# Gate columns and q/k norms moved into the input stage's groups, and retention with two heads on the two row halves of the array

**Trace summary.** One profiled execution on the slowest core, in us unless ns is written; L12 is line 12 of the kernel. 1 busy time (PEld: TensorE's weight loads), 2 busy tenths in 40 slices (PEclk: granted clock), 3 DMA queues, 4 the chain that ended last, 5 costly groups with the idle time before them and its releaser, 6 DMA issues.

```text
span 3084.5 us, 50659 instructions
## 1 busy us (share of the span) xinstructions
PE 2943.6 (95%) x20003; PEld 2820.9 (91%) x20003; DVE 1692.1 (55%) x2602; ACT 869.4 (28%) x1185; POOL 393.9 (13%) x321
## 2 busy tenths in 40 slices
PE   5999999999898889999999999999997999999998
PEld 3999999998568789999999999999995779999998
DVE  4697876353335554688777645352635766332325
ACT  4212124222211112521212521212522655312123
POOL 2000003000022342300000300000300553000002
PEclk8999999997778988999999999999997999999999
DMA  7454553222000000435544433332320003232222
GB/s 241 126 161 152 148 150 124 82 68 77 1 11 1 0 0 8 148 125 167 160 136 136 123 99 106 96 95 82 123 83 18 1 2 110 69 84 80 69 81 102
DMA packets 331880, 281.17 MB, mean 91 GB/s; under 512 B 9836, under 2 KB 292584, under 8 KB 331752
## 3 DMA queue, kind: packets, MB, share of 16 engines
q1 hardware_dynamic: 331752, 279.42, 29.7%
HBM read 275.72 MB, written 3.67 MB: 91 GB/s over the span
## 4 chain that ended last, share of the span: by engine, by line
PE 83%; DVE 6%; issue 4%; ACT 2%; POOL 2%; DVEq 0%; POOLq 0%; ACTq 0%
PE ps L316 66%; PE ps L1398 2%; PE ps L1410 2%; PE ps L820 2%; PE ps L1408 2%; PE ps L1751 1%; PE ps L1764 1%; PE ps L1175 1%; POOL sq_acc L471 1%; PE ps L847 1%; PE ps L1159 1%; DVE w_lo L297 1%; PE ps L1741 1%; PE ps L1011 1%; POOL h_raw L511 1%
## 5 line engine op out<-in xcount | busy, mean ns | idle before, releaser
L316 PE MATMUL ps<-h_hi,w_hi 128*128 128x320 f32 x3712 | 1152.0, 310 | 13.7 <-DVE h_lo L538 4.9
L316 PE MATMUL ps<-h_hi,w_lo 128*128 128x320 f32 x3712 | 1148.8, 309 | 0.0
L316 PE MATMUL ps<-h_lo,w_hi 128*128 128x320 f32 x3712 | 1148.7, 309 | 0.0
L316 PEld LDWEIGHTS ps<-h_hi,w_hi 128*128 128x128 f32 x3712 | 698.6, 188 | 17.1 <-issue 10.6
L316 PEld LDWEIGHTS ps<-h_lo,w_hi 128*128 128x128 f32 x3712 | 698.6, 188 | 0.2
L316 PEld LDWEIGHTS ps<-h_hi,w_lo 128*128 128x128 f32 x3712 | 698.4, 188 | 0.0
L290 ACT CAST w_hi<-w_raw 128x2048 fp32r<-128x2048 f32 x188 | 357.7, 1903 | 640.4 <-PE ps L316 614.2
L297 DVE TENSOR_TENSOR w_lo<-w_raw,w_hi 128x2048 fp32r<-128x2048 f32 x188 | 432.1, 2298 | 127.4 <-ACT w_hi L290 127.4
L316 PE MATMUL ps<-hid_hi,w_hi 128*128 128x320 f32 x1408 | 437.0, 310 | 0.0
L316 PE MATMUL ps<-hid_hi,w_lo 128*128 128x320 f32 x1408 | 435.1, 309 | 0.0
L316 PE MATMUL ps<-hid_lo,w_hi 128*128 128x320 f32 x1408 | 435.0, 309 | 0.0
(11 more groups left out here) (243 smaller groups left out, 2860.2 us busy)
## 6 DMA issues: line engine op xcount, KB each, us to landing
w_raw<-in_ffn_w_in_dram SPq DMA_DIRECT2D x176, 512.0 KB, 5.3
mod_raw<-in_mod_w_dram SPq DMA_DIRECT2D x64, 1024.0 KB, 5.2
w_raw<-in_ffn_w_out_dram SPq DMA_DIRECT2D x96, 512.0 KB, 4.4
w_raw<-in_even_w_in_dram SPq DMA_DIRECT2D x28, 512.0 KB, 4.2
w_raw<-in_ffn_w_out_dram SPq DMA_DIRECT2D x32, 384.0 KB, 5.4
mod_first<-in_mod_w_dram SPq DMA_DIRECT2D x4, 2048.0 KB, 18.9
w_raw<-in_even_w_out_dram SPq DMA_DIRECT2D x16, 512.0 KB, 4.3
w_raw<-in_odd_w_out_dram SPq DMA_DIRECT2D x16, 512.0 KB, 4.4
```

The costliest lines, as they stand in the source:

```text
L316: mm = nc.tensor.matmul(ps[:, 4 * s + 2 * n + b, 0:HALF], w[s][:, k, cols], v[:, k, b * HALF:(b + 1) * HALF], start=(first and k == 0), st ...
```

**Old kernel.**

| what | value |
|---|---|
| median of 3 runs | 3081.78 us (3073.76 to 3086.42) |
| the profiled execution: time, span | 3086.27 us, 3084.5 us |
| PE busy | 2943.6 us, 95% of the span |
| DVE, ACT, POOL busy | 1692.1 us (55%), 869.4 us (28%), 393.9 us (13%) |
| mean granted TensorE clock | 0.954 of 2.4 GHz |
| input stage of the even mixer | 548 to 732.1 us |
| gate columns to the start of the delta rule | 732.1 to 881.3 us |

**Computes.**

```
def even_mixer(h, w_in, w_out, decay_logit, ret_norm_w, conv_w, a_log, dt_bias, gdn_norm_w, s0_ret, s0_gdn):
    rq, rk, rv, rg, gq, gk, gv, gg, ga, gb = _split(h @ w_in, EVEN_SPLITS)
    rk_h = heads(rk, RET_HEADS) * RET_DK ** -0.5
    log_gamma = jax.nn.log_sigmoid(decay_logit.astype(jnp.float32))
    o_f, sr_f = chunk_decay_linear_attn(rq_h, rk_h, rv_h, g_f, s0_ret[:, 0])
    o_b, sr_b = chunk_decay_linear_attn(flip(rq_h), flip(rk_h), flip(rv_h), g_b, s0_ret[:, 1])
    qkv = jax.nn.silu(short_conv(jnp.concatenate([gq, gk, gv], axis=-1), conv_w))
    q = l2norm(heads(cq, GDN_HEADS)) * GDN_DK ** -0.5
    k = l2norm(heads(ck, GDN_HEADS))
    g = -jnp.exp(a_log.astype(jnp.float32)) * jax.nn.softplus(ga + dt_bias.astype(jnp.float32))
    beta = jax.nn.sigmoid(gb).transpose(2, 0, 3, 1)
    od_f, sg_f = chunk_gated_delta_rule(q, k, v, g[0], beta[0], s0_gdn[:, 0])
```

**Modification.** Gate columns: the 16 columns' high and low parts become one stationary operand of 32 columns, and the tokens move past it (32 matmuls of 320 columns, in group 4). ACT copies the 32 rows out, five small products add high and low and turn them (group 5), and DVE and ACT work out the decays beside groups 5 to 7. The norms: ACT squares q (in groups 8, 9) and k (11, 12) by halves of the tokens, four heads' sums go to four strips of 32 output partitions (`pe_qk_sums`), one root and one reciprocal serve four heads, and the spread uses 32 rows of the array a head (`pe_qk_spread`, groups 10, 11, 13 and one after the last). A piece of PE's work stands ahead of chunk 3 of a group (`between`) after a wait for the group before to be evicted, or ahead of chunk 6 (`later`). All groups on PE and those from 4 on DVE and ACT are unrolled. Retention runs two heads at once: their scores on rows 0 to 63 and 64 to 127, each with banks of its own; all four strips have a place, and ACT evicts the second head. The tables are loaded after the last group.

```
             for k in range(kn):
+                if between is not None and k == 3:
+                    pe.wait_ge(group_out, g)
+                    between(pe)
+                if later is not None and k == 6:
+                    later(pe)
...
+                    if r in freed:
+                        pe.wait_ge(*freed[r])
+                    pe_group(pe, GROUPS[name] + 2 * i + s, s, KT, h_hi, h_lo, between=between.get(r), later=later.get(r))
...
-            sp.wait_ge(ab_mm, 1)
+            sp.wait_ge(group_mm, GROUPS["even_in"] + 14)
             sp.dma_start(dist[:, :, :], ins["c_dist"]).then_inc(ret_in, 16)
...
+                        if isinstance(r, int) and r == 5:
+                            dve_gates_raw(dve)
+                        if isinstance(r, int) and r == 7:
+                            dve_gates_sums(dve)
+                        if isinstance(r, int) and r in (9, 12):
+                            dve_qk_rec(dve, 0 if r == 9 else 1)
+                        if isinstance(r, int) and r in (10, 11, 13):
+                            dve_qk_scale(dve, (10, 11, 13).index(r))
...
+                        if isinstance(r, int) and r in (8, 11):
+                            act_qk_squares(act, 0 if r == 8 else 1, 0)
+                        if isinstance(r, int) and r in (9, 12):
+                            act_qk_squares(act, 0 if r == 9 else 1, 1)
+                            act_qk_root(act, 0 if r == 9 else 1)
                         act_split(act, g0 + r + 2, s)
...
+                for j in range(4):
+                    nc.tensor.matmul(ps[32 * j:32 * j + 32, qk_bank(n) + b, 0:HALF], ones[:, 0:32],
+                                     qk_sq[j][:, :], start=True, stop=True).then_inc(tn_sq_mm, 1)
...
+                    mm = nc.tensor.matmul(ps[:, 4 * s + 2 * k + b, 0:HALF], rep4[32 * j:32 * j + 32, 0:1].to_broadcast([32, P]),
+                                          qk_r[32 * j:32 * j + 32, b * HALF:(b + 1) * HALF], start=True, stop=True)
...
+                if h == 1:
+                    act.wait_ge(sr_mm, 1)
+                    for k in range(2):
+                        nc.scalar.copy(sro[:, 4 * k:4 * k + 4, :].rearrange("p h n -> p (h n)"),
+                                       ps[64 * k:64 * k + RDK, 7, :]).then_inc(sr_out, 1)
...
+                for s in range(2):
+                    q = slice(64 * s, 64 * s + 64)
+                    nc.tensor.matmul(ps[:, score_bank(s, m), 0:c1 - c0], proj[q, RK0 + p, i * P:(i + 1) * P],
+                                     proj[q, RQ0 + p, c0:c1], start=True, stop=True).then_inc(sc_mm, 1)
...
+                    else:
+                        pe.wait_ge(sr_out, 2)
...
-            pe_ab(pe)
-            pe_cum(pe)
-            pe_tnorm_sums(pe, "gdn_qk")
-            pe_tnorm_spread(pe, "gdn_qk", 2)
-            pe.wait_ge(tn_out, 8)
+                         between={4: pe_ab, 5: pe_ab_turn, 7: pe_cum, 9: pe_qk_sums(0, 0), 10: lambda pe: pe_qk_spread(pe, 0),
+                                  11: lambda pe: pe_qk_spread(pe, 1), 12: pe_qk_sums(1, 0), 13: lambda pe: pe_qk_spread(pe, 2)},
+                         later={9: pe_qk_sums(0, 1), 12: pe_qk_sums(1, 1)},
+            pe.wait_ge(group_out, GROUPS["even_in"] + 14)
+            pe_qk_spread(pe, 3)
```

More of the change, by code:

```diff
@@ L318, in pe_half_step, with pe_group @@
             return mm
-        def pe_group(pe, g, s, kn, hi, lo, ready=None, mod=None, after_mod=None, halves=(0, 1)):
+        def pe_group(pe, g, s, kn, hi, lo, ready=None, mod=None, after_mod=None, halves=(0, 1), between=None, later=None):
             pe_group_free(pe, g)
@@ L755, in act_linear, with pe_linear_in @@
                 act_late_half(act, *NEXT[name], GROUPS[name] + groups)
-        def pe_linear_in(pe, name, groups, a):
+        def pe_linear_in(pe, name, groups, a, static=1, freed={}, between={}, later={}):
             def body(i):
@@ new lines, in pe_qk_sums, with sums, qk_bank, act_qk_root @@
+        def pe_qk_sums(n, b):
+            def sums(pe):
+                pe.wait_ge(tn_sq, 8 * n + 4 * b + 4)
+                for j in range(4):
+                    nc.tensor.matmul(ps[32 * j:32 * j + 32, qk_bank(n) + b, 0:HALF], ones[:, 0:32],
+                                     qk_sq[j][:, :], start=True, stop=True).then_inc(tn_sq_mm, 1)
+            return sums
+        def qk_bank(n):
+            return (0, 4)[n]
+        def act_qk_root(act, n):
+            act.wait_ge(tn_sq_mm, 8 * n + 8)
+            nc.scalar.activation(qk_r[:, :].rearrange("p (b n) -> p b n", b=2), ps[:, qk_bank(n):qk_bank(n) + 2, 0:HALF],
+                                 ACT.Sqrt, bias=eps[:, :]).then_inc(tn_sd, 1)
@@ L1004, in pe_ab @@
         def pe_ab(pe):
             pe.wait_ge(ab_lo_ready, 1)
-            pe.wait_ge(group_out, GROUPS["even_in"] + 14)
+            for k in range(KT):
+                for b in range(2):
+                    for v in (h_hi, h_lo):
+                        mm = nc.tensor.matmul(ps[0:32, 4 + b, 0:HALF], ab_st[:, k, :], v[:, k, b * HALF:(b + 1) * HALF],
+                                              start=(k == 0 and v is h_hi), stop=(k == KT - 1 and v is h_lo))
+            mm.then_inc(ab_rows_mm, 1)
@@ L1008, in pe_ab, with act_ab_rows, pe_ab_turn @@
+        def act_ab_rows(act):
+            act.wait_ge(ab_rows_mm, 1)
+            nc.scalar.copy(ab_rows[0:32, :].rearrange("p (b n) -> p b n", b=2), ps[0:32, 4:6, 0:HALF]).then_inc(ab_rows_out, 1)
+        def pe_ab_turn(pe):
+            pe.wait_ge(ab_rows_out, 1)
             for b in range(TT):
-                for k in range(KT):
-                    for v, w, first, last in ((h_hi, ab_hi, True, False), (h_lo, ab_hi, False, False), (h_hi, ab_lo, False, True)):
-                        mm = nc.tensor.matmul(ps[:, 0, 16 * b:16 * b + 16], v[:, k, b * P:(b + 1) * P], w[:, k, :],
-                                              start=(first and k == 0), stop=(last and k == KT - 1))
+                mm = nc.tensor.matmul(ps[:, 0, 16 * b:16 * b + 16], ab_rows[0:32, b * P:(b + 1) * P], ab_sel[0:32, :],
+                                      start=True, stop=True)
@@ L1188, in bass_hybrid_step @@
+                for s in range(2):
+                    pe.wait_ge(sc_ready, 2 * m + s + 1)
+                    out = ps[:, 3 + 4 * s, 0:NCTX] if i == 0 else ps[:, 4 + 2 * s, :]
+                    nc.tensor.matmul(out, proj[:, RV0 + 2 * p + s, i * P:(i + 1) * P], sc[s][m % 2][:, 0:(P if i == 0 else NLAT)],
+                                     start=(i == 0), stop=(i in (0, TT - 1))).then_inc(sc_used, 1)
         STEPS = {"prep_mm": ("rows_mm", "kk_mm", "kq_mm", "kt_mm"),
```

211 lines of the change are left out of this document (127 added, 84 removed).

**After the run.** Run time went down by 2.3%.

The changed kernel takes 3011.53 us (median of 4 runs, 3009.22 to 3011.92) against 3084.1 us for the kernel before (4 runs, 3073.76 to 3088.08). The ratio is 0.9768, with a 95% interval of 0.9743 to 0.9794: faster. The profiled execution took 3011.53 us too, with a span of 3009.6 and a mean granted clock of 0.968 (before: 3086.27, 3084.5 and 0.954).

The account below looks back on a forecast made before the run. PE was taken to bound the kernel; 17 + 17 + 44 = 78 us against 149.2, 71 less, made the profiled execution 3015 and, 4.5 lower, the median 3011. The range was 2996 to 3040.

Parts of the forecast that it names:

- A: Input stage: work put into its groups adds 17 us of PE time, where before it added nothing.
- B: From the last input group to the end of the kdt products: 17 us, bounds 13 and 18.5, against 73.7 before.
- C: Retention, from the end of the kdt products to the delta rule: 44 us, against 75.5 before.
- changes of form: PE switching tile form: 0.20 us each at the high clock; nine inserted pieces pay two each, 3.6 in all.
- the waits: PE stops before chunk 6 in groups 9 and 12 for the second half of the squares: 1.4 us together.
- t0: End of the kdt products, where retention's count starts: predicted 17 us after the last input group.
- long unit: Retention step of two heads and one key tile, eight in all: 2.96 us at high clock, 5.7 at low.
- low end: Fastest case: A 12, B 13, C 38 with the clock up one unit earlier; 86 us less, 2996.
- The clock staying low through retention: Rival: retention stays at the low clock, C 63 us, gain 52, kernel 3030; chance 0.20.
- Row halves one after the other: Rival: row halves not side by side; 3027 us at high clock, 3054 at low; chance 0.15.
- Groups at 1.2 GHz: Rival: inserted pieces and waits cost the input groups their high clock; 116 us more, 3127; chance 0.02.
- Waits or loads that eat up the gain: Rival: constants' loads or waits in groups eat nearly all the gain, within 0.5%; chance 0.03.

Follow-up runs that it names:

- after: The kernel with the whole change applied, against the kernel before: 3011.53 us, ratio 0.9768.
- Experiment 6: Changed kernel with the retention tables loaded ahead of the last output slab instead of behind it: 3008.74 us in one run.
- experiment 4: Changed kernel with the two heads' steps put apart, each head's score followed by its own output: 3061.18 us; a further run for a trace took 3062.81.
- experiment 5: Changed kernel with each long pair of scores cut into two pairs of 256 columns, the first head's output between them: 3015.54 us.
- experiment 1: Changed kernel with retention as in the kernel before, one head at a time; gates and norms stay in the groups: 3044.73 us.
- experiment 2: Changed kernel with the squares, sums, roots, reciprocals and spreads of q and k all behind the last input group: 3030.56 us.
- Experiment 3: Changed kernel with the gate columns, still 32 products, and their chain behind the last input group: 3008.89 us.

**Why the prediction was right.**

**The sum.** On after's scale the three parts are A = 749.0 - 732.1 - 1.5 = 15.4, B = 766.6 - 749.0 = 17.6 and C = 806.6 - 766.6 = 40.0: 73.0 against a predicted 78. The sum was 5 us too long, and the profiled execution came out at 3011.5 instead of 3015. That the median was met to half a microsecond is luck: the 4.5 us that I took off from the profiled execution to the median were not there after the change, and they cancelled the 5.

**A, 17 predicted, 15.4 measured.** The terms hold one by one. Gate columns: group 4 took 18.64 (592.97 to 611.61), 4.56 over 14.08, where I had 4.7 and two changes of form. So this piece pays no change at all; it is of the same kind as the stream around it but for its 32 columns. The fp32 pieces do pay: a spread takes 1.46 of PE's time in group 11 (15.54 from the eviction of group 10 to that of group 11, less 14.08), just the 1.07 and two changes of 0.20 that I had. The running sums, fp32 too but on all 128 rows and columns, take 0.66 in group 7 (14.74 from eviction to eviction, 641.18 to 655.92), of which 0.59 lie between their first start and the next matmul's (646.26 to 646.85). So they pay under 0.1 at their borders: it is the strips that cost, and hardly the type. The rule of the Trainium skill, "TensorEngine Tiling (Array Packing)", Key Properties, that a change of tiling mode drains TensorE, is borne out for the strips; the gate columns show no drain, and the trace does not tell whether 32 columns in the first strip count as a change of mode. With the changes that the gate columns did not pay, the waits make up what A was too long: they were 0.31 each, not 0.7. PE came to chunk 6 after 11.5 us, as reckoned, but the squares were done after 11.75 instead of 12.0. (The 1.8 for the turn and the running sums is 1.7 by its own factors, which changes nothing.)

**B, 17 predicted, 17.6 measured.** The chain was the one named: values done, factors waiting for the s0r load behind the slab. The values were done 10.4 after the last group, not 8.8, which the wait hid (3.2 and ten units of 0.5 are 8.2; for the 0.6 to 8.8 the prediction had no row). Experiment 6 shows that this wait was real and on the path; without it t0 comes 13.8 after the last group, where I had 13. What I called the last two output slabs are the two loads of one slab; the 1.0 MB was right.

**C, 44 predicted, 40.0 measured.** Here lies the mis-sized term. The initial state came at 8.2 after t0 (8.3 predicted), the first long unit at 13.0 (12.9), and a unit at the high clock lasted 2.97 (2.96). But I let "the first two" long units run low, at 9.4. The clock was up as the first of them began (its scores took 1.16 instead of 1.13), so all eight ran at the high clock. Two units at the high clock with one pair of scores done are 2 x 2.96 - 1.05 = 4.9, and the 4.5 between this and 9.4 account for all that C was too long (44.4 before rounding). My low end had allowed one unit fewer, not two.

**The rivals.** The clock staying low through retention is refuted by the 0.99; experiments 4 and 5 bear out the reason given against it, that pairs fill the rows, and in experiment 1 the clock stays low without them. What these runs do not try is the one-head order without its wait of 1.43, behind which the clock fell; the first trace of experiment 4, which kept 1.00 over a wait of 0.98, leaves it open that such a kernel would have stayed high. Row halves one after the other: refuted by four records in 1.13. The Trainium skill, "TensorE: Matmul & The Clock Gate", Part 3, Measured speedup vs the span model, has 3.07 for four row tiles; by an estimate from that figure a pair would have been 1.1 long at the high clock instead of 0.85. No such loss shows: one head's step alone has the same length in the trace, and in experiment 2 four row strips take no longer than two. Groups at 1.2 GHz: refuted by 1.00 over 156 us. Waits or loads that eat up the gain: 0.6 us in the groups and 3.85 at the tables, both as small as summed.

**What the prediction did not see.** It gave the gain to the stretch as a whole. Experiment 3 shows that the gates could have stayed behind the last group: their chain would have lain beside the loads that the same change had made late, and most of what they brought was the shorter form of their products.

**What to carry to other kernels.**

Moving a chain of small steps into a busy stretch pays if nothing covers it where it stands: the norms paid 19 us for 8.6 us of PE, the gates nothing, because PE and ACT waited for loads at that place anyway as long as these came late. Where a change frees a stretch, look for the load or the copy that is late next and whose cover is gone; here such edits brought another 11.6 us by the medians, 9.0 of them seen in that stretch. And with steps that fill half of the rows, bring two of them onto the array together: beside their own time they can cost every other step its clock.

**What was not expected of the hardware.**

- A stream of fp32 steps that alternates between 64 and 128 rows mostly kept the level it had. From a low start it stayed at 0.50 for 36 us of a full PE, and in one trace for nearly all of retention; once at 1.00, after a rise that is not explained, it kept it for 23 us, over a wait of 0.98. With filled rows the clock rose in every trace, by 779.4 in after and by 783.6 with twice the changes of form.
- Column strips and row strips of fp32 matmuls run fully side by side: eight records of 320 columns in 0.75 us on four column strips, four records of 512 columns on two row halves in 1.13, and at the low clock sixteen records of 320 columns on four row strips in 2.53, where eight on two strips take 2.50.
- The clock can fall while PE has work: in experiment 3 PE resumed at 743.3 from a wait of 1.58 and at the high clock (1.34 for a spread), the gate products then slowed to 0.267 apart (745.33 to 745.60), and from 748.5 on they were 0.147 apart again.
